# A mixture-of-experts layer on one NeuronCore: 51 expert blocks in place of 52, with another split of the slots

## The diff under test

Two ranks move from 128 slots to 64: 25 ranks have 128 slots and 33 have 64. The list has 32 whole blocks and 19 pairs in place of 34 and 18. The string that orders them changes with it: in its first part the C blocks stand closer, and the last B is gone.

```diff
-FIXED, WIDE, PLAIN = 3, 3, 27
+FIXED, WIDE, PLAIN = 3, 3, 25
 CAPS = [3 * HALF] * FIXED + [4 * HALF, 3 * HALF, 3 * HALF] + [P] * PLAIN + [HALF] * (E - FIXED - WIDE - PLAIN)
-ORDER = "CFCGCBBCBBYCBBX" + "CBB" * 10 + "B"
+ORDER = "CFCGCBCBYCBBXCB" + "CBB" * 10
```

## What the kernel has to compute

```python
def moe_ffn(h, ...):                    # h: 512 tokens x 1024
    scores = sigmoid(h @ w_router)      # 64 experts, 8 groups; 4 groups kept, then the 8 best experts
    idx, wts = ...                      # 8 experts and 8 weights for each token
    # for each expert e, over the tokens that chose it:
    y = (silu(rows @ w_gate[e]) * (rows @ w_up[e])) @ w_down[e]   # 1024 -> 256 -> 1024
    out[tok] += y * w
    return out + shared_expert(h)
```

## Baseline

| what | value |
|---|---|
| median of 3 runs | 1080.85 us (1080.49 to 1085.73) |
| profiled execution, its own time | 1082.33 us |
| its span, first to last instruction | 1080.5 us |
| PE busy | 999.0 us, 92% of the span |
| DVE / ACT / POOL busy | 457.4 / 196.8 / 160.1 us |
| bytes moved by DMA | 298.49 MB |

### One profiled run, no edit

One profiled execution on the slowest core, in us unless ns is written; L12 is line 12 of the kernel. 1 busy time (PEld: TensorE's weight loads), 2 busy tenths in 40 slices (PEclk: granted clock), 3 DMA queues, 4 the chain that ended last, 5 costly groups with the idle time before them and its releaser, 6 DMA issues.

```text
span 1080.5 us, 12706 instructions
## 1 busy us (share of the span) xinstructions
PE 999.0 (92%) x4414; PEld 501.4 (46%) x4415; DVE 457.4 (42%) x1139; ACT 196.8 (18%) x402; POOL 160.1 (15%) x125
## 2 busy tenths in 40 slices
PE   4799989999999989999999999999997988989973
PEld 3245557677455533444444454444443443444431
DVE  0388667676366742333342333233232222323215
ACT  2121155554101211111111111111110111111101
POOL 1000050000001011222222122122111111111110
PEclk9899999999999999999999999999998999999996
DMA  9975293010301497898999999999999999999533
GB/s 368 391 281 217 79 386 130 2 79 2 125 39 60 189 378 264 311 372 300 371 388 375 347 383 388 381 377 391 358 354 349 373 357 340 363 368 346 211 105 153
DMA packets 56070, 298.49 MB, mean 276 GB/s; under 512 B 12090, under 2 KB 12346, under 8 KB 28866
## 3 DMA queue, kind: packets, MB, share of 16 engines
q1 hardware_dynamic: 40452, 261.95, 61.0%
q0 software_dynamic: 14976, 33.59, 12.4%
q10 hardware_dynamic: 576, 2.10, 0.5%
HBM read 282.89 MB, written 35.67 MB: 295 GB/s over the span
## 4 chain that ended last, share of the span: by engine, by line
PE 71%; SPq 12%; DMA 11%; DVE 4%; issue 1%; ACT 1%; DVEq 0%; POOLq 0%; ACTq 0%
PE psum L1098 17%; PE psum L1239 9%; PE psum L1104 8%; DMA ring<-in_w_up_dram 6%; PE psum L1074 5%; PE psum L1257 4%; PE psum L956 4%; SPq L488 4%; PE psum L998 4%; SPq L489 4%; PE psum L1010 3%; PE psum L1022 3%; SPq L493 3%; PE psum L1215 3%; PE psum L974 3%
## 5 line engine op out<-in xcount | busy, mean ns | idle before, releaser
L1715 DVE SCALAR_TENSOR_TENSOR pmix<-psum,iw,pmix 128x256 f32<-128x256 f32 x52 | 25.2, 484 | 336.4 <-ACT pmix L845 336.4
L1098 PE MATMUL psum<-ring,lnr 128*128 128x512 f32 x352 | 154.9, 593 | 2.3 <-ACT lnr L836 2.1
L1239 PE MATMUL psum<-ring,lnr 128*64 128x512 f32 x384 | 134.6, 620 | 11.8 <-DMA ring<-in_w_up_dram 5.3
L1735 DVE TENSOR_TENSOR xm<-psum,joint 128x1024 f32<-128x1024 f32 x52 | 63.7, 1225 | 99.1 <-PE psum L1104 65.3
L628 POOL DMA_INDIRECT acc_rows<-xm,sidx x52 | 83.8, 1612 | 141.6 <-DVE xm L1735 72.7
L1098 PEld LDWEIGHTS psum<-ring,lnr 128*128 128x128 f32 x352 | 65.1, 190 | 76.6 <-issue 74.1
L836 ACT ACTIVATE lnr<-psum 128x512 f32<-128x512 f32 x104 | 56.4, 595 | 222.1 <-PE psum L1215 211.3
L845 ACT ACTIVATE pmix<-psum 128x256 f32<-128x256 f32 x52 | 20.0, 384 | 345.2 <-PE psum L1098 209.7
L1104 PE MATMUL psum<-kq,vr 128*128 128x512 f32 x160 | 73.5, 603 | 0.0
L1239 PEld LDWEIGHTS psum<-ring,lnr 128*64 128x64 f32 x384 | 41.2, 142 | 67.0 <-issue 63.5
L1239 PE MATMUL psum<-joint,lnr 128*64 128x512 f32 x112 | 55.0, 649 | 9.1 <-DMA ring<-in_w_up_dram 9.1
(11 more groups left out here) (250 smaller groups left out, 1356.1 us busy)
## 6 DMA issues: line engine op xcount, KB each, us to landing
ring<-in_w_gate_dram SPq DMA_DIRECT2D x43, 1024.0 KB, 12.4
ring<-in_w_up_dram SPq DMA_DIRECT2D x43, 1024.0 KB, 28.3
kq<-in_w_down_dram SPq DMA_DIRECT2D x31, 1024.0 KB, 30.4
ring<-in_w_down_dram SPq DMA_DIRECT2D x22, 1024.0 KB, 26.6
ring<-in_w_mod_dram SPq DMA_DIRECT2D x8, 2048.0 KB, 8.3
joint<-in_w_gate_dram SPq DMA_DIRECT2D x11, 1024.0 KB, 12.5
joint<-in_w_up_dram SPq DMA_DIRECT2D x11, 1024.0 KB, 26.3
joint<-in_w_down_dram SPq DMA_DIRECT2D x11, 1024.0 KB, 27.3
```

Source lines behind the costliest of these rows:

```text
L1098: last = mm(PS[bank].rearrange("p (u f) -> p u f", u=2), lhs(c), w[:, :, c, :], start=(c == 0), stop=(c == DC - 1))
L1239: last = mm(PS[i % 2][r, :].rearrange("p (u f) -> p u f", u=2), x[:, P * c + HALF * h:P * c + HALF * h + HALF], w[h][:, :, c, :], start=(c ...
L1735: V.tensor_tensor(ysb[i % 2].rearrange("p (b n) -> p b n", b=2), PS3[:, 4:6, :], g2v, ALU.mult).then_inc(y_out, 1)
```

## A guess before measuring

The expert stage was taken as PE-bound for some 32 blocks, then delivery-bound for 20. Terms -1.35 - 2.2 + 1.3 + 0.5 = -1.75 us gave 1079 us in the median, range 1069 to 1085.

## On the chip

The edit saved 0.85% of the run time.

The 51-block kernel takes 1073.92 us in the median (1070.43 to 1074.41, 5 runs) against 1082.57 for the kernel before in 5 runs (1080.49 to 1085.73). The ratio is 0.9915, 95% interval 0.9895 to 0.9934: **about 8.7 us faster**. Measured a second time, with other runs of both, it was 1075.46 against 1081.78, ratio 0.9944 (0.9928 to 0.9961), 6.3 us. Forecast were 1079, "no change that can be measured" as the likeliest, and 1069 to 1085 as the range. The time lies in the range, on the side of rival B, and just outside the likeliest case's own 1074 to 1085; the second measurement lies inside both.

What follows compares the result with a forecast made beforehand.

Steps and rivals of the forecast that it cites:

- rival B: Expert stage: PE sets the pace and the removed block is saved in full, -11.75 us, 1069; chance 0.24.
- the likeliest case: Expert stage: delivery-bound with the block mostly given back, 1079 us, own range 1074 to 1085; chance 0.64.
- step 1: PE's own work: 51 periods between first and last start become 50, -11.75 us if nothing else spoke.
- Step 2: Before block 48: one more expert must land, 9.89 us; last start moves -1.9 to -0.8, taken -1.35 us.
- Step 3: From 480 to 520 us: extra expert uses idle DMA time, 0 to -4.4 us, half taken, -2.2.
- Step 4: Load queue full 38 us sooner, running at 356 instead of 382 GB/s: 0 to +2.6 us, half taken, +1.3.
- Step 5: Tail: L523's loads run beside the last scatter but one, at most +4.1 us, down to -3; taken +0.5.
- C: Queue hole at the wide pair, 538 to 562 us: 10.7 us of idle DMA, +9.9, 1091; chance 0.10.
- D: A rank holding more tokens than slots runs a further block in series behind the rest, 1115; chance 0.02.
- The early period: Sign: first start to about block 29 stays at 11.765 us a block.
- PE's waits up to 26 us or more: Sign: PE's waits for w_up rise from 18.6 us to 26 or more.
- The first wait two or three blocks sooner: Sign: the first of PE's waits for w_up comes two or three blocks sooner.

Runs made afterwards that it cites:

- e4: Kernel before (52 blocks), three quarters of each w_up load left out from the seventh gate/up load on: first to last start 598.7 us.
- e5: 51-block changed kernel, three quarters of each w_up load left out from the seventh gate/up load on: first to last start 586.4 us.
- e2: Changed kernel's slots and 51 blocks, but the first 21 blocks in the old order: 1079.0 us, ratio 0.9964 to the kernel before.
- e6: The changed kernel run once more, unaltered, with a second profile: 1075.46 us, ratio 0.9944 to the kernel before.
- e3: Slots and 52 blocks of the kernel before, with the pairs one step closer in the order: 1081.42 us, ratio 0.9985.
- e1: Kernel before, with only the loads of the second accumulator half (L523) moved one block later: 1082.99 us, ratio 1.0004.
- e9: Changed kernel with four of L1334's identity products done twice to fill PE's pause: 1076.44 us, ratio 0.9938 to the kernel before.
- e7: Changed kernel's slots and 51 blocks, with the wide ranks moved behind two groups of pair and singles: 1069.53 us, ratio 0.9894.
- e10: Changed kernel's slots and blocks, wide ranks spread late in the order, four of L1334's products done twice: 1066.29 us, ratio 0.9840.

## Looking back

### Why the prediction was right or wrong

*What bounds the kernel, and step 1:* right. A block is worth 11.0 us without the weights (e4, e5), 0.75 short of the period; PE waits for w_up late, before and after, 18.6 and 20.6 us.

*Step 2, the extra expert's price:* right in its mechanism and near in size. e2, which has nothing else, shows 9.0 us for 9.89 and the last start 2.0 us sooner for 1.35. The 9.89 held the experts' rows too, and a block less brings no rows more; that this is the difference is not shown.

*Step 3, the idle time:* **this term was mis-sized, and it is the main miss.** It took half of the 4.4 us between 480 and 520. Against e2, which fills nothing there, block 48 comes 4.6 us (4.4 in e6) sooner: the whole of it. Part is seen in bytes: from 400 to 520 the changed kernel moved 80 us at 311 and 40 at 357 GB/s, e2 80 at 320 and 40 at 314: 39.2 and 38.2 MB. That 1.0 MB is 2.8 us at 361 GB/s. The rest shows as a faster stretch from 780 to 900: 365 GB/s (364 in e6, 365 in e3, which has the early order too) for 358 in e2, 359 before and 361 in e1. Against e2 that is 0.8 MB or 2.2 us. Why it ran faster is not shown, so it is in part luck that the whole 4.4 us came out, where the idle share of the priced stretch fell only from 0.11 to 0.03. The list of releases, one later and three sooner, was no reason for a half.

*Step 4, an earlier full queue:* the queue came, its price did not. The first w_up issue that takes SP over 3 us, before the change and then after it:

```profile
732.27 3.45 SPq L489 DMA_DIRECT2D ring<-in_w_up_dram  x1
```

```profile
697.62 3.60 SPq L489 DMA_DIRECT2D ring<-in_w_up_dram  x1
```

These loads landed 38.0 and 36.4 us later, so the queue was full 35 us sooner, 38 forecast. But from 697 to 732 both kernels moved 382 GB/s, the one with a full queue and the other without, and from 697 to 760 it was 378 for 383, which is 0.3 MB or 0.9 us. The late rate is 361 and 360 GB/s in the two profiles, 356 before. So here the full queue by itself did not lower the rate, which the step had left open; +1.3 was too much.

*Step 5, the tail:* the loads moved as forecast:

```profile
1027.02 1.98 SPq L523 DMA_DIRECT2D xres<-acc_rows  x4
```

They are issued 7.5 us behind the last start, for 8. The scatter beside them took 6.20 and 6.93 us in the changed kernel, 6.13 in e2, 7.17 in e1 and 7.83 in e9: 0 to 1.7 more than 6.14, +0.5 forecast. The doubling that the Trainium skill's rule would allow (DMA: Bandwidth & Descriptors, Queues, rings and completion order, engines alternate packet by packet) is not seen: the most is 27%. But the loads were under way for only part of each scatter, 2.2 to 5.4 us of it, so a full overlap stays unmeasured. The lower end of the step, L1338 at full clock, came in the first profile and by 1.1 us in the second: a term that differs from one execution to the next, and that one profile cannot size. The two measurements' 8.7 and 6.3 us differ by as much.

With the measured terms the sum is -2.0 (e2) - 4.5 + 0 and -3.1 or -0.3 for the tail: -9.6 or -6.8, for a forecast of -1.75. So the likeliest outcome, "within 0.5%", missed in the first measurement (0.85%, interval 0.66 to 1.05) and lies on the edge in the second (0.56%, 0.39 to 0.72), though the likeliest case's mechanism is what happened.

*The rivals.* B in full (1069) is about as near to the first measurement as the forecast, and is not what happened: PE does not set the pace behind block 33, and 4 of 11 us are given back. Its milder form, more idle time filled and 6 us or more saved, is what came; the prediction had the same thing as the lower end of step 3. The 425 GB/s of the Trainium skill (DMA: Bandwidth & Descriptors, Bandwidth) for a core that loads alone is not borne out: in the windows of 80 us and more shown here no run passes 384. C, a hole in the queue, did not come: the gate/up loads paused from 543.5 to 561.8, but the one ahead of the pause landed 23.6 us after its issue, and from 538 to 562 the engines moved 375 GB/s. D did not: no block ran behind the list.

*What would show it.* The early period: kept, block 27 starts at 718.89 for 718.24. Block 48 later by 5 to 12 us: 4.4, just missed. PE's waits up to 26 us or more: 20.6, missed. Step 3 is one reason; the other is that not all of a late pair's delay is a wait for w_up: in e2 the delay was 9.0 us, and these waits grew by 5.4, to 24.0. The first wait two or three blocks sooner: missed, it stayed at block 33, but took 5.4 us for 0.7. DMA share above 0.89: 0.97. L523 behind the last start: yes.

### What to carry to other kernels

Where a stage is first bound by its engine and then by its loads, the bytes and the idle time of the DMA engines before the change of regime set the end: order the early work so that buffers turn over from the first block, and put work whose data is already there where the loads are behind. Price a step that moves loads by the idle share of the stretch into which they move, and ask which other stretch it empties: here the whole came back, in e7 about half. Of two coupled edits, run each alone: here the slots brought 3.4 us and the order 1.0 to 1.6, and both together 6.3 to 8.7.

### What the runs showed of the hardware that was not expected

The granted clock at the very end is worth 1 to 3 us by itself, and not by the kernel alone: of the changed kernel's two profiles one ran L1338's first eight instructions in 3.71 us at a granted clock of 1.00, behind a pause of 2.6, the other in 5.41 at 0.68, behind 4.1. With work in the pause (e9, e10) they took 3.45 and 3.71, and in e9 that work itself was on the path.

The best version that was run is e10: wide ranks later and the pause filled, 1066.29 us, 0.9840 of the kernel before.
